# Up projection of a gated feed-forward in fp32 by seven products of parts instead of eight

**Profiler page.** The page is one execution under the profiler, slowest core; times in us unless marked ns, Lnnn a source line. Parts: engine busy times, 40 slices in busy tenths (PEclk is TensorE's granted clock), DMA queues, the critical chain, the costliest instruction groups (busy, mean ns, idle before and its releaser), DMA issues.

```text
span 1301.0 us, 20937 instructions
## 1 busy us (share of the span) xinstructions
PE 1158.8 (89%) x8442; PEld 794.0 (61%) x8443; DVE 445.8 (34%) x1006; ACT 226.5 (17%) x489; POOL 122.4 (9%) x72
## 2 busy tenths in 40 slices
PE   6999999999999999999998999777878667887765
PEld 5646488888448878888858985534444333443432
DVE  2213132332662614442564312522332212233224
ACT  1302022122002211064210201211111101111111
POOL 0550030000770000000102000200000000000000
PEclk9999999999999999999998999989999878999988
DMA  9438747653437454432443095499999999699995
GB/s 326 145 129 319 267 146 273 244 202 133 143 132 239 129 194 160 163 130 71 118 136 130 1 372 214 175 402 423 429 429 428 427 430 430 250 430 428 429 430 239
DMA packets 88167, 334.84 MB, mean 257 GB/s; under 512 B 24353, under 2 KB 25505, under 8 KB 72882
## 3 DMA queue, kind: packets, MB, share of 16 engines
q1 hardware_dynamic: 72850, 331.94, 64.8%
q10 hardware_dynamic: 15264, 2.13, 1.0%
HBM read 332.22 MB, written 1.84 MB: 257 GB/s over the span
## 4 chain that ended last, share of the span: by engine, by line
PE 75%; DMA 14%; DVE 4%; issue 4%; ACT 1%; SPq 1%; POOL 0%; DVEq 0%; ACTq 0%
PE ps L534 18%; PE ps L707 12%; DMA main<-in_w_up 11%; PE ps L1157 9%; PE ps L731 4%; PE ps L544 4%; PE ps L588 4%; PE ps L1172 3%; DMA main<-in_w_gate 3%; PE ps L1044 2%; PE ps L1138 2%; PE ps L1111 1%; PE ps L674 1%; PE ps L921 1%; DMA main<-in_l_gla_w_in 1%
## 5 line engine op out<-in xcount | busy, mean ns | idle before, releaser
L1157 PE MATMUL ps<-main 128*32 128x256 f32 x2176 | 178.1, 430 | 82.6 <-issue 36.6
L534 PE MATMUL ps<-main 128*128 128x256 f32 x1088 | 239.0, 382 | 0.9 <-DMA main<-in_l_gla_w_in 0.9
L534 PEld LDWEIGHTS ps<-main 128*128 128x128 f32 x1088 | 207.2, 191 | 32.9 <-issue 3.4
L1157 PEld LDWEIGHTS ps<-main 128*32 128x32 f32 x2176 | 92.0, 123 | 169.3 <-issue 118.5
L707 PE MATMUL ps<-main 128*128 128x256 f32 x704 | 152.6, 379 | 0.4 <-DVE main L1551 0.4
L707 PEld LDWEIGHTS ps<-main 128*128 128x128 f32 x704 | 133.5, 190 | 19.1 <-issue 0.9
L2051 DVE TENSOR_TENSOR main<-main,ps 64x256 f32<-64x256 f32 x34 | 14.4, 423 | 197.8 <-ACT main L1490 131.3
L1634 DVE SCALAR_TENSOR_TENSOR main<-ps,cols,main 128x255 f32<-128x255 f32 (+1 forms) x88 | 38.4, 478 | 95.6 <-ACT main L1303 92.5
L1172 PE MATMUL ps<-main 128*32 128x256 f32 x1088 | 65.8, 382 | 2.5 <-ACT main L1496 1.2
L731 PE MATMUL ps<-main 128*128 128x512 f32 x154 | 66.5, 593 | 0.8 <-DVE small L1664 0.8
L1111 PE MATMUL ps<-main 128*32 128x256 f32 x560 | 46.8, 389 | 11.6 <-DMA main<-in_w_up 8.0
(11 more groups left out here) (365 smaller groups left out, 1213.4 us busy)
## 6 DMA issues: line engine op xcount, KB each, us to landing
main<-in_w_up SPq DMA_DIRECT2D x32, 2048.0 KB, 25.9
main<-in_w_gate SPq DMA_DIRECT2D x32, 2048.0 KB, 21.4
main<-in_w_down SPq DMA_DIRECT2D x32, 2048.0 KB, 27.7
main<-in_w_in SPq DMA_DIRECT2D x15, 2048.0 KB, 7.8
main<-in_w_ada SPq DMA_DIRECT2D x12, 2048.0 KB, 9.9
main<-in_l_ffn_w_up SPq DMA_DIRECT2D x22, 1024.0 KB, 4.8
main<-in_l_gla_w_in SPq DMA_DIRECT2D x6, 2048.0 KB, 13.9
main<-in_l_ffn_w_down SPq DMA_DIRECT2D x11, 1024.0 KB, 5.0
```

The costliest lines, as they stand in the source:

```text
L534: m = pe.matmul(ps[:, banks[m4 // 2], (m4 % 2) * T:(m4 % 2) * T + T], chunk8(n)[:, k, m4 * P:(m4 + 1) * P], act[:, k, :], start=(k == 0), ...
L1157: m = pe.matmul(ps[q * SLOTS:(q + 1) * SLOTS, 5, 0:T], rows[:, k, :], w, start=(k == 0), stop=(k == KD - 1))
```

**Old kernel.**

| | before |
|---|---|
| median of three runs (lowest, highest) | 1302.85 us (1299.45, 1306.9) |
| the profiled execution: time, span | 1302.8 us, 1301.0 us |
| mean granted TensorE clock | 0.965 |
| busy, share of the span: TensorE matmul, weight load | 1158.8 us (89%), 794.0 us (61%) |
| VectorE, ScalarE, GpSimd | 445.8, 226.5, 122.4 us |
| the chain that ended last, by engine | PE 75%, DMA 14%, DVE 4%, issue 4% |
| line 707, the up projection: matmul records, busy | 704, 152.6 us |
| line 731, the down projection: matmul records, busy | 154, 66.5 us |

**Computes.**

```python
def conv_ffn(x, w_up, conv_w, conv_b, w_down):
    s = x.shape[1]
    u = x @ w_up
    u_pad = jnp.pad(u, ((0, 0), (CONV_WIDTH - 1, 0), (0, 0)))
    u = sum(u_pad[:, j:j + s] * conv_w[j] for j in range(CONV_WIDTH)) + conv_b
    gate, up = jnp.split(u, 2, axis=-1)
    return (jax.nn.silu(gate) * up) @ w_down
...
        x = x + mixers[layer % N_MIXERS](rms_norm(x, norm1[layer]))
        x = x + conv_ffn(rms_norm(x, norm2[layer]), *ffns[layer])
```

```python
        x = layer_norm(alpha * x + (1.0 + gt1) * y, ln_g[l, 0], ln_b[l, 0])
        h = x * (1.0 + sc2) + sh2
        y = hier_moe(h, w_route_grp[l], w_route_exp[l], w_gate[l], w_up[l], w_down[l])
        x = layer_norm(alpha * x + (1.0 + gt2) * y, ln_g[l, 1], ln_b[l, 1])
```

**Modification.** The tile's product is cut in two along the depth (parts of 512), along the channels (gate and up) and along the tokens (2 x 128). The eight products of parts become seven, in the form of Strassen and Winograd, each of four matmuls with 128x128 weights and 128 token columns. GpSimd makes four sums of a tile's weights (four operations of 128x512), VectorE four sums of the tokens once. Three of the products are accumulated in one PSUM bank (X); ScalarE copies its state to SBUF after each of them, and VectorE assembles the four quarters of the result with four adds of 128x128 from the copies and from banks Y, Z and Q. The seventh product of a tile, and its add, convolution, SiLU and product, come in the round of the next tile. The table of weight sums takes a buffer that the down weights of pair 2 used, which now load after the up projection.

Besides: 25 small products at the start for 14; one PSUM bank is cleared later, behind the first gather of the experts; the experts whose weights arrive in two parts gather the next tokens between gate and up; GpSimd starts the residual rows later; and in the last layer norm ScalarE makes the statistics of the second token half (a sum with a copy to SBUF, a sum of squares) that VectorE made.

```diff
         up_w = [unit(12 + s).rearrange("p (k g c) -> p k g c", k=KD, g=2) for s in range(2)]
+        up_t = [unit(u).rearrange("p (n k c) -> p n k c", n=4, c=P) for u in (11, 9)]
+        tok_sums = unit(1).rearrange("p (n k t) -> p n k t", n=4, t=P)
+        up_parts = unit(4, 0, 3 * P).rearrange("p (n t) -> p n t", n=3)
+        UP_X, UP_Y, UP_Z, UP_Q = 3, 2, 1, 6
+        UP_LAST = 7 * FT
         NPAIR = FT // 2
...
                 if used is not None:
-                    sp.wait_ge(S["up_done"], used)
+                    sp.wait_ge(S["up_done"], 7 * used - 1)
+                    sp.wait_ge(*after("up_tables", 4 * used))
                 sp.dma_start(unit(12 + s), I["l0_ffn_w_up"][bass.ds(i, 1)].rearrange("i p c -> p (i c)")).then_inc(S[f"up{s}_loaded"], 16)
 
             def load_down(p):
 
+                if p == 2:
+                    sp.wait_ge(S["up_done"], 7 * (FT - 2) + 8)
                 if p >= 3:
...
 
-            small_products(14, 7)
+            small_products(25, 7)
             pe.wait_ge(S["rows_scaled"], 2)
...
             turn_rows(xn, (4, 5, 6, 7), "turned", BY_HALF)
-            def ff_up(i, s, free):
-                pe.wait_ge(S[f"up{s}_loaded"], (i // 2 + 1) * 16 if isinstance(i, int) else free[1])
-                if free[0] is not None:
-                    pe.wait_ge(S["conv_ready"], free[0])
-                for g in range(2):
-                    for k in range(KD):
-                        if isinstance(i, int) and i == 0 and g == 0 and k % 4 == 0:
-                            pe.wait_ge(S["turned_copied"], 6 + k // 2)
-                        m = pe.matmul(ps[:, 4 + s, g * T:(g + 1) * T], up_w[s][:, k, g, :], hT[:, k, :],
-                                      start=(k == 0), stop=(k == KD - 1))
+            def up_product(b, left, right, first):
+
+                for k in range(4):
+                    m = pe.matmul(ps[:, b, 0:P], left[:, k, :], right[:, k, :], start=(first and k == 0), stop=(k == 3), skip_group_check=True)
                 m.then_inc(S["up_done"], 1)
+
+            gate_top, gate_low, up_low = ([w[:, h:h + 4, g, :] for w in up_w] for h, g in ((0, 0), (4, 0), (4, 1)))
+            h_low = hT[:, 4:8, :]
+
+            def up_corner(i, s):
+
+                up_product(UP_Q, up_t[s][:, 3], h_low[:, :, P:], False)
+
+            def ff_up(i, s, loaded, first=False):
+
+                pe.wait_ge(S[f"up{s}_loaded"], loaded)
+                if first:
+                    pe.wait_ge(S["turned_copied"], 6)
+                else:
+                    pe.wait_ge(S["up_copied"], i * 3)
+                up_product(UP_X, gate_top[s], hT[:, 0:4, 0:P], True)
+                if first:
+                    pe.wait_ge(S["turned_copied"], 8)
+                else:
+                    pe.wait_ge(S["up_added"], i * 4 - 2)
+                    pe.wait_ge(*after("up_tables", i * 4))
+                    up_corner(i - 1, 1 - s)
+                up_product(UP_Y, gate_low[s], h_low[:, :, 0:P], True)
+                if first:
+                    pe.wait_ge(*after("tok_sums", 2))
+                pe.wait_ge(*after("up_tables", i * 4 + 2))
+                pe.wait_ge(S["up_copied"], i * 3 + 1)
+                up_product(UP_X, up_t[s][:, 1], tok_sums[:, 1], False)
+                if not first:
+                    pe.wait_ge(S["up_added"], i * 4)
+                up_product(UP_Q, up_t[s][:, 0], tok_sums[:, 0], True)
+                if first:
+                    pe.wait_ge(*after("tok_sums", 3))
+                pe.wait_ge(*after("up_tables", i * 4 + 3))
+                pe.wait_ge(S["up_copied"], i * 3 + 2)
+                up_product(UP_X, up_t[s][:, 2], tok_sums[:, 2], False)
+                if first:
+                    pe.wait_ge(*after("tok_sums", 4))
+                    pe.wait_ge(S["mod_ready"], 1)
+                up_product(UP_Z, up_low[s], tok_sums[:, 3], True)
 
...
                 for name in PART:
+                    if name == "p2" and p == 0:
+                        pe.wait_ge(S["up_added"], 4 * FT - 1)
+                    if name == "p7" and p == 0:
+                        pe.wait_ge(S["up_copied"], 3 * FT)
+                    if name == "p5" and p == 0:
+                        pe.wait_ge(S["up_added"], 4 * FT)
                     if name == "p6":
...
 
-            ff_up(0, 0, (None,))
-            ff_up(1, 1, (None,))
+            ff_up(0, 0, 16, first=True)
+            ff_up(1, 1, 16)
             ada(1, 0, range(3, 4))
             with pe.Fori(1, FT // 2) as i:
-                ff_up(i * 2, 0, (i * 2 - 1, i * 16 + 16))
-                ff_up(i * 2 + 1, 1, (i * 2, i * 16 + 16))
+                for s in range(2):
+                    ff_up(i * 2 + s, s, i * 16 + 16)
+            pe.wait_ge(S["up_added"], 4 * FT - 2)
+            pe.wait_ge(*after("up_tables", 4 * FT))
+            up_corner(FT - 1, 1)
             ada_turn(1, 7)
...
                       skip_group_check=True).then_inc(S["ranks_done"], 1)
-            clear(range(0, 2))
+            clear((0,))
             pe.wait_ge(S["tables_ready"], 2)
...
 
-            def gate_up(s, n, rows, parted=None):
+            def gate_up(s, n, rows, parted=None, between=None):
 
                 pe.wait_ge(S["xs_ready"], n)
                 for quarters in ((0, 1), (2, 3)) if parted is not None else ((0, 1, 2, 3),):
                     if parted is not None and quarters[0] == 2:
+                        between()
                         up_loaded(s, parted)
...
 
-            def turn_hidden(n):
+            def turn_hidden(n, frees=None):
                 pe.wait_ge(S["h_ready"], n + 1)
                 for t in range(2):
                     m = pe.transpose(ps[:, 5, T + t * P:T + (t + 1) * P], hrows[:, t * P:(t + 1) * P], ident)
+                    if frees is not None and t == 0:
+                        m.then_inc(frees, 1)
                 m.then_inc(S["h_turned"], 1)
...
                 n, gathered = pe.snap(blocks), pe.snap(gathers)
-                gate_up(s, gathered, xsel[s], uses if parted else None)
-                if group_start:
-                    turn_selection(selg3, n + 2)
-                gather((s + 1) % NSLOT, frees=S["gate_up_free"])
-                turn_hidden(n)
+                if parted:
+                    gate_up(s, gathered, xsel[s], uses, lambda: gather((s + 1) % NSLOT))
+                    turn_hidden(n, frees=S["gate_up_free"])
+                else:
+                    gate_up(s, gathered, xsel[s])
+                    if group_start:
+                        turn_selection(selg3, n + 2)
+                    gather((s + 1) % NSLOT, frees=S["gate_up_free"])
+                    turn_hidden(n)
                 if group_start:
...
             turn_gathered()
+            clear((1,))
             for e in range(PEELED):
...
             norm_root(2, [x[:, j, :] for j in range(NT)], NT)
-            def ff_taps(done, s, i):
-                act.wait_ge(S["up_done"], done + 1)
+            def ff_taps(s, i):
+                act.wait_ge(S["up_added"], i * 4 + 4)
                 for g in range(2):
                     act.activation(conv[s][:, g, :], ps[:, 4 + s, g * T:(g + 1) * T], ACT.Identity,
                                    scale=cols[:, bass.ds(COLS["conv_w"][0] + 2 * 2 * FT + g * FT + i, 1)],
                                    bias=cols[:, bass.ds(COLS["conv_b"][0] + g * FT + i, 1)]).then_inc(S["conv_tap"], 1)
-                act.wait_ge(S["conv_ready"], done + 1)
+
+            def ff_silu(s, i):
+                act.wait_ge(S["conv_ready"], i + 1)
                 act.activation(sig[s], conv[s][:, 0, :], ACT.Silu).then_inc(S["gate_sig"], 1)
 
-            ff_taps(0, 0, 0)
-            ff_taps(1, 1, 1)
+            def up_copies(i, s, first=False, taps_free=None):
+
+                if first:
+                    act.wait_ge(S["turned_copied"], 8)
+                    act.wait_ge(S["up_done"], 1)
+                else:
+                    act.wait_ge(S["up_added"], i * 4 - 3)
+                    act.wait_ge(S["up_done"], i * 7)
+                act.activation(up_parts[:, 0], ps[:, UP_X, 0:P], ACT.Copy).then_inc(S["up_copied"], 1)
+                if not first:
+                    if taps_free is not None:
+                        act.wait_ge(S["hm_ready"], taps_free)
+                    ff_taps(1 - s, i - 1)
+                act.wait_ge(S["up_done"], i * 7 + 3)
+                act.activation(up_parts[:, 1], ps[:, UP_X, 0:P], ACT.Copy).then_inc(S["up_copied"], 1)
+                act.wait_ge(S["up_done"], i * 7 + 5)
+                act.activation(up_parts[:, 2], ps[:, UP_X, 0:P], ACT.Copy).then_inc(S["up_copied"], 1)
+                if not first:
+                    ff_silu(1 - s, i - 1)
+
+            up_copies(0, 0, first=True)
+            up_copies(1, 1)
             take_ada(1, 0)
             with act.Fori(1, FT // 2) as i:
                 for s in range(2):
-                    act.wait_ge(S["hm_ready"], i * 2 + s - 1)
```

(104 more changed lines are left out.)

**Outcome.** Change in run time: -0.48%.

| | before | after |
|---|---|---|
| median (lowest, highest), 20 runs each | 1305.59 us (1299.45, 1311.51) | 1298.37 us (1292.44, 1303.92) |
| ratio, 95% interval | | 0.9952 (0.9939 to 0.9966) |
| the profiled execution: time, span | 1302.8, 1301.0 us | 1298.34, 1296.5 us |
| busy: TensorE matmul, VectorE, ScalarE, GpSimd | 1158.8, 445.8, 226.5, 122.4 us | 1145.4, 487.1, 246.1, 237.2 us |

The ratio is worth 6.3 us (the two profiled executions lie 4.5 us apart). The forecast was 11.3 us. With TensorE 13.4 us less busy, the question is where that went.

What follows compares the result with a forecast made beforehand. The prediction took TensorE to set the pace in the up projection, with ScalarE and VectorE waiting; 13.5 - 3 - 2 + 1.8 + 1 = 11.3 us less gave 1291.5 us, range 1279 to 1306, with 0.72 for faster.

Steps and rivals of the forecast that it cites:

- A record of 128 columns: Up projection matmuls: 113 ns a record against 217 ns for 256 columns; 22 tiles go from 152.6 to about 139 us, 13.5 less.
- ScalarE's copies between products: Up projection: the X bank is copied after each of three accumulations, about 0.9 us a copy; put at 0.15 us a tile, 3 us.
- The ends cost 2 us: Up projection stage: token sums at the start and the longer VectorE queue before the second modulation cost 2 us more.
- Nothing was put down for loads: Up projection: the prediction's sum has no term for TensorE waiting on loads there.
- GpSimd's 5.1 us of weight sums: Up projection: GpSimd's four operations of 1.27 us a tile, 5.1 us, fit just inside a tile's 6.3 us.
- 1.8 us from the last layer norm: End of the kernel: VectorE loses the second token half's statistics while ScalarE works beside it, 1.8 us less.
- 1 us from the router: Router and reordered gather ahead of the experts: put at 1 us less, since the experts wait for DMA.
- The gain is passed on behind the stage: Behind the up projection TensorE stays busy, 342.6 of 350 us, so the gain should be passed on.

**Why the prediction was wrong.**

The forecast was 11.3 us less: 13.5 from 22 tiles at 6.3 us for 6.9, 3 back for TensorE waiting on ScalarE's copies, 2 back at the ends of the stage, 1.8 and 1 from the last layer norm and the router. Measured is a ratio of 0.9952 (0.9939 to 0.9966), 6.3 us, little more than half. The range of 1279 to 1306 us held the time of 1298.37.

**The main cause of the measured outcome: the feed-forward gained 1.2 us in the profiled executions for the 8.5 forecast, as VectorE's operations with both inputs in SBUF wait for GpSimd, which now works all through the stage; most of the time won came from the parts behind it.** With only those later parts (the layer norm's statistics on ScalarE, the bank cleared and the residual rows made later, the gather between gate and up) on the old kernel the ratio was 0.9955 (0.9926 to 0.9985), the same as for all of it. That ratio alone leaves room for 4 us either way; the 1.2 us come from the rows of one profiled execution of each kernel, and the two agree. The seven products won some 14 us on TensorE and lost nearly all of it at the two ends of their stage, 8 to 9 us, and on loads in it, 4.5 us.

Point by point:

- *A record of 128 columns (each fp32 matmul leaves two records) takes 113 ns, so the products gain 13.5 us: right.* In the undisturbed second part of the loop 424 records took 47.62 us, 112 ns each; 1232 of them are 138 us, for 152.6 before.
- *ScalarE's copies between products cost 0.15 us a tile, 3 us: not so, they cost nothing.* No wait of TensorE for ScalarE is in the stage; with the loads moved 1120 records ran in 125.28 us, 112 ns each, without a gap.
- *The ends cost 2 us: the step that failed, by about 6 us.* This term stood for the sums of the tokens at the start and VectorE's longer queue at the end; no row was given for its size, and nothing in it stood for GpSimd or for the clock. While GpSimd works, VectorE's operations with both inputs in SBUF wait for it: the token sums took 1.6 us each for 0.7, the hidden rows' sums 1.2 for 0.3. TensorE stood 2.13 us at the start and 3.65 us at the end of the stage (0.8 before), 5 us more. And behind each stand its granted clock was 0.50, 1.2 GHz, which cost another 1.6 us at the start (88 records in 11.67 us, 10.09 at full clock) and 1.7 at the end (138 records in 61.2 us; at full clock 124 took 53.5, which makes 59.5 for 138). That is 8.3 us, where 2 stood in the sum. Making GpSimd wait for VectorE at both places, and taking the second modulation ahead of the sums, brought the sums back to 0.70 and 0.29 us, the clock to full, and the ratio to 0.9918 (0.9888 to 0.9949), an interval that still overlaps the change's own; the feed-forward was 5.9 us shorter in the rows. The sums of the next pair then lay beside GpSimd's delayed ones, and TensorE stood 1.8 us there.
- *Nothing was put down for loads, with no reason given: a second step that failed, 4.5 us.* Four loads of 2 MB for a later stage run between the loads of the tiles. At the old pace the tiles waited for none; at 6.3 us a tile and with weight sums to be made first, TensorE waited four times. With these loads issued later, beside the two waits of GpSimd, the loop ran without a wait, in 125.3 us for 129.8, and the ratio was 0.9905 (0.9874 to 0.9937).
- *GpSimd's 5.1 us of weight sums fit into a tile's 6.3: right for TensorE, and yet the seed of the failure.* Its operations took 1.29 to 1.41 us, the loop never waited for them, but GpSimd was at work in 102.7 of the 130 us from 186 to 316 us, so beside most of VectorE's operations. In the loop itself that did no harm: the product with the SiLU took 1.05 us for 0.43 and VectorE had the time.
- *1.8 us from the last layer norm: right, 2.0.* *1 us from the router: too small.* The first expert starts 2.8 us earlier, counted from the end of the feed-forward. GpSimd's residual rows (two operations of 2.36 us) had held up VectorE's gate weights: one operation on two elements a partition took 1.80 us and takes 0.16, one on sixteen took 2.19 and takes 0.17, now that GpSimd starts behind them. About 0.6 of the 2.8 us is the gather that starts earlier, ahead of a cleared bank; the two were not tried apart. The experts then took 0.8 us longer.
- *The gain is passed on behind the stage: right up to the experts, not through them.* From the end of the feed-forward to the first route products five of the six profiled kernels take 429.4 to 429.5 us; the sixth took 426.2, as its clock stayed full behind a stand of TensorE of 1.31 us where it fell to half in the others. In the experts, where DMA is at 0.95 to 0.97 of its time, only a part arrives: three variants of the changed kernel that reached the first expert at 825.8, 820.9 and 816.3 us reached the last placement at 1283.4, 1280.5 and 1276.6, seven tenths of the difference, and the kernel with the later parts alone reached them at 827.1 and 1285.0, against 832.1 and 1287.2 before, less than half of it. Where the rest is lost was not tried.

The parts of the feed-forward add up within half a microsecond: 14.2 us won (152.6 - 138.4); lost are 4.4 at the start of the stage (16.1 us for 104 records that need 11.7 at 112 ns), 4.5 on loads, 2.9 and 1.7 at the end (the stand of 0.8 us before taken off). That leaves 0.7 us, and 1.2 were measured. Outside this sum stands a gap of 1.7 to 1.9 us just ahead of the stage, in the small products of the second modulation, which all four kernels with the new stage have and the old one does not; the old one has 1.84 us in the group of such products before, where the changed one has 0.39. The profile names nothing that TensorE waits for there, and its cause stays open.

The slowed sums could have been read in the trace before. In the down projection, where GpSimd was already at work, the same sums stood there, of one form and size (the kernel before; VectorE's rows, then GpSimd's):

```profile
331.12 0.29 DVE L1653 TENSOR_TENSOR main<-main 128x128 f32<-128x128 f32 x1 [2.15 <-PE ps L731]
331.44 1.24 DVE L1654 TENSOR_TENSOR main<-main 128x128 f32<-128x128 f32 x1
332.72 1.24 DVE L1655 TENSOR_TENSOR main<-main 128x128 f32<-128x128 f32 x1
...
331.16 1.38 POOL L2145 TENSOR_TENSOR main<-main 128x512 f32<-128x512 f32 x1 [154.19 <-PE ps L731]
332.49 1.32 POOL L2146 TENSOR_TENSOR main<-main 128x512 f32<-128x512 f32 x1
```

The first sum starts 0.04 us ahead of GpSimd and takes 0.29 us; the next ones take 1.24, the length of a GpSimd operation. There it cost nothing, since TensorE was busy with other products. The Trainium skill tells of this in SBUF — State Buffer, section "SBUF: two separate sides": VectorE and GpSimd share a pair of ports that works as an exclusive lock for a whole instruction, and a VectorE operation with two SBUF inputs contends for it with a GpSimd operation that reads SBUF. The rows agree: 0.29 us alone, about 1.24 beside an operation of 1.3, and, in the changed kernel, 0.30 for the adds with one input in PSUM beside the same kind of GpSimd work.

**What to carry to other kernels.**

When work is given to GpSimd, list every VectorE operation with both inputs in SBUF that lies beside it, and price it at the length of a GpSimd operation, not at its own; in the middle of a loop this may be free, at the start and end of a stage it stands on TensorE's path. The clock may fall behind such a stand, which cost 3.3 us here on top of 5.0 us of standing. Make GpSimd wait for such sums where they are on the path: two waits in its queue, with one small VectorE operation taken ahead, gave back about 4 us here by the ratios, whose intervals overlap, and 5.9 us of the feed-forward by the rows. And a stage whose compute gets shorter has less room for the loads of later stages between its own.

**What the runs showed of the hardware that was not expected.**

- The granted clock fell to 0.50 after stands of TensorE of 2.13 and 3.65 us, but stayed at 1.00 after one of 2.0 us in the kernel with only the end of the stage mended. In the second block, where TensorE stands 1.31 us among shorter waits at the same products in all six kernels, it fell to half in five profiled executions, which cost 3.3 us, and stayed at 1.00 in the sixth. The Trainium skill, TensorE: Matmul & The Clock Gate, section "What's actually happening", tells of the same two states, half and full, set by how busy the array has been; the rows show these two levels, 0.50 and 1.00, with values between them only in windows that hold both.
- A sum of VectorE on 128x128 took 0.29 us alone and 1.24 beside GpSimd, a factor of four, while GpSimd's own operations grew only from 1.27 us to 1.41 at the most on average.
- Four waits for weights in which TensorE is seen idle for 2.8 us lengthened its loop by 4.5.
